# A transformer layer with 32 routed experts: slot numbers per token, one tile loop per engine, and expert weights loaded in another order

## The diff under test

VectorE computes for each token its two slot numbers (`slot_of`) over all tiles at once, and GpSimd takes 64 off them for each next tile, in one loop over tiles on GpSimd, ScalarE and VectorE in place of loops over experts and their tiles (TensorE keeps its loop over experts). The row numbers of the results are kept in `y_all`, one column a tile, in place of three buffers that they were shifted through. The first gather stands ahead of the loop and of the wait for the tile counts. Its selection comes straight from the places of expert 0, ahead of the tile counts. On TensorE a block's router runs one block earlier, and VectorE routes four blocks ahead of the last one. Set 3 of the weights is loaded between the stores of the first normed rows (its place in SBUF is freed by moving the normed rows and the routing tables), down 1 is one load, and gate 2 follows the last store of normed rows, with up 2 and down 2 behind it.

```diff
@@ -129,7 +129,7 @@
-        kv_f = ext[:, 640:1920]
+        route_f = sums_f[:, 940:2200]
...
-        place_e = rstd_row[:, 0:320].rearrange("p (e c i) -> p e c i", e=NE, c=2)
+        one_g = route_f[:, 920:940].rearrange("p (i e) -> p i e", i=NT)
+        slot_b = rstd_row[:, 0:320].rearrange("p (k i e) -> p k i e", k=2, i=NT)
+        slot_a = rstd_row[:, 320:480].rearrange("p (i e) -> p i e", i=NT)
...
-        y_new = sb("y_new", [P, 1], U32)
-        y_next = sb("y_next", [P, 1], U32)
-        y_mid = sb("y_mid", [P, 1], U32)
+        y_all = sb("y_all", [P, TILES_MAX + 4], U32)
         row_u = sb("row_u", [P, 1], U32)
-        tile_tt = sb("tile_tt", [P, 2, NT])
-        zero_nt = sb("zero_nt", [P, 2, NT])
+        step_of = sb("step_of", [P, 2, NT])
+        next_of = sb("next_of", [P, 2, NT])
...
-        hf = [reg_x[:, D * (i % 4):D * (i % 4) + D] for i in range(NT)]
+        hf = [band[:, 4096 + D * (i % 3):4096 + D * (i % 3) + D] for i in range(NT)]
...
-        place_b, place_c = [sums_f[:, 2028 + 10 * n:2038 + 10 * n].rearrange("p (c i) -> p c i", c=2) for n in range(2)]
+        slot_of, place_c = [sums_f[:, 2028 + 10 * n:2038 + 10 * n].rearrange("p (c i) -> p c i", c=2) for n in range(2)]
...
@@ -372,40 +371,37 @@
             sp.wait_ge(s["op_out"], 4)
             load_gate(0, 0)
             sp.wait_ge(s["glu_ps"], GB)
-            sp.dma_start(down_m[1][:, 0:2048], down_v[1][:, 0:2048]).then_inc(s["down_part"], 16)
+            load_down(1, 1)
             sp.wait_ge(s["op_ps"], NT)
+            sp.wait_ge(s["weighed"], GB)
+            sp.wait_ge(s["states_out"], 32)
+            sp.wait_ge(s["cache_out"], 16 * 2 * (NB + 2))
             load_up(1, 1)
+            early = [lambda: load_gate(3, 3), lambda: load_down(3, 3), lambda: load_up(3, 3)]
             for i in range(NT - 1):
                 sp.wait_ge(s["op_out"], NT + i + 1)
                 sp.dma_start(rows_of(resid_scr)[:, i], resid[:, i, :]).then_inc(s["resid_kept"], 16)
                 sp.wait_ge(s["ffn_done"], i + 1)
                 sp.dma_start(hf_rows[i], hf[i]).then_inc(s["hf_kept"], 16)
-
+                if i < 3:
+                    early[i]()
             sp.wait_ge(s["op_ps"], 2 * NT)
             load_gate(1, 1)
-            load_gate(2, 2)
             sp.wait_ge(s["op_out"], 2 * NT)
             sp.dma_start(rows_of(resid_scr)[:, NT - 1], resid[:, NT - 1, :]).then_inc(s["resid_kept"], 16)
             sp.wait_ge(s["ffn_done"], NT)
             sp.dma_start(hf_rows[NT - 1], hf[NT - 1]).then_inc(s["hf_kept"], 16)
-            sp.dma_start(down_m[1][:, 2048:4096], down_v[1][:, 2048:4096]).then_inc(down_in[1], 16)
+            sp.wait_ge(s["hf_kept"], 16 * NT)
+            load_gate(2, 2)
             sp.wait_ge(s["ffn_sq"], NT)
             sp.wait_ge(s["resid_kept"], 16 * NT)
             sp.wait_ge(s["xf_tr"], NT)
             load_up(2, 2)
             load_down(2, 2)
-            sp.wait_ge(s["hf_kept"], 16 * NT)
-            load_gate(3, 3)
-
             sp.wait_ge(s["pos_done"], 1)
-
-            sp.wait_ge(s["states_out"], 32)
-            sp.wait_ge(s["cache_out"], 16 * 2 * (NB + 2))
-            load_up(3, 3)
-            load_down(3, 3)
...
@@ -547,60 +540,49 @@
-            pool.wait_ge(s["ffn_sq"], NT)
             put_rows()
             pool.wait_ge(s["hf_kept"], 16 * NT)
+            pool.wait_ge(s["idx_ready"], 1)
+            gather()
             pool.wait_ge(s["pos_done"], 1)
-            pool.sem_inc(s["base_step"], 1)
-            with pool.Fori(0, NE) as e:
-                first, end = tiles_of(pool, e)
-                pool.wait_ge(s["base_step"], e + first + 1)
-                pool.tensor_copy(place_b, place_e[:, bass.ds(e, 1)].rearrange("p e c i -> p (e c) i"))\
-                    .then_inc(s["base_step"], 1)
-                with pool.Fori(first, end) as w:
-                    pool.wait_ge(s["base_step"], e + w + 2)
-                    pool.wait_ge(s["sel_ready"], w + 1)
-                    pool.tensor_tensor(place_c, place_b, zero_nt[:], ALU.add).then_inc(s["place_ready"], 1)
-                    pool.wait_ge(s["place_ready"], w + 1)
-                    pool.tensor_tensor(place_b, place_b, tile_tt[:], ALU.subtract).then_inc(s["base_step"], 1)
-                    pool.wait_ge(s["idx_ready"], w + 1)
-                    pool.wait_ge(s["xt_ready"], w + 1)
-                    gather()
-                    pool.wait_ge(s["y_kept"], 16 * w + 16)
-                    pool.sem_inc(s["row_asked"], 1)
-                    pool.tensor_copy(y_now[:], y_next[:]).then_inc(s["y_moved"], 1)
...
-                    pool.tensor_copy(y_mid[:], y_new[:]).then_inc(s["y_shift"], 1)
-                    pool.wait_ge(s["y_copied"], w + 2)
-                    pool.wait_ge(s["y_shift"], w + 1)
-                    put_rows()
-
-            pool.sem_inc(s["place_ready"], 2)
...
-            put_rows()
+            with pool.Fori(0, tiles) as w:
+                pool.wait_ge(s["sel_ready"], w + 3)
+                pool.sem_inc(s["row_asked"], 1)
+                pool.tensor_scalar(slot_of, slot_of, -float(TT), None, ALU.add).then_inc(s["slot_step"], 1)
+                pool.wait_ge(s["slot_step"], 5 * w + 1)
+                pool.sem_inc(s["row_asked"], 1)
+                pool.tensor_scalar(step_of[:, 0], slot_of[:, 1], 0.0, None, ALU.is_ge)
+                pool.tensor_scalar(step_of[:, 1], slot_of[:, 1], float(TT), None, ALU.is_lt).then_inc(s["slot_step"], 1)
+                pool.wait_ge(s["slot_step"], 5 * w + 2)
+                pool.sem_inc(s["row_asked"], 1)
+                pool.tensor_tensor(place_c[:, 1], step_of[:, 0], step_of[:, 1], ALU.mult)
+                pool.tensor_tensor(next_of[:, 0], slot_of[:, 1], slot_of[:, 0], ALU.subtract).then_inc(s["slot_step"], 1)
+                pool.wait_ge(s["slot_step"], 5 * w + 3)
+                pool.sem_inc(s["row_asked"], 1)
+                pool.tensor_tensor(next_of[:, 1], next_of[:, 0], place_c[:, 1], ALU.mult).then_inc(s["slot_step"], 1)
+                pool.wait_ge(s["slot_step"], 5 * w + 4)
+                pool.sem_inc(s["row_asked"], 1)
+                pool.tensor_tensor(place_c[:, 0], next_of[:, 1], slot_of[:, 0], ALU.add).then_inc(s["slot_step"], 1)
+                pool.wait_ge(s["slot_step"], 5 * w + 5)
+                pool.sem_inc(s["place_ready"], 1)
+                pool.wait_ge(s["idx_ready"], w + 2)
+                pool.wait_ge(s["xt_ready"], w + 2)
+                gather()
+                pool.wait_ge(s["y_kept"], 16 * w + 16)
+                pool.sem_inc(s["row_asked"], 1)
+                pool.tensor_copy(y_now[:], y_all[:, bass.ds(w, 1)]).then_inc(s["y_moved"], 1)
+                pool.wait_ge(s["y_moved"], w + 1)
+                pool.wait_ge(s["y_copied"], w + 2)
+                put_rows()
+
+            for n in range(2):
+                pool.wait_ge(s["y_kept"], 16 * tiles + (16 + 16 * n))
+                pool.sem_inc(s["row_asked"], 1)
+                pool.tensor_copy(y_now[:], y_all[:, bass.ds(tiles + n, 1)]).then_inc(s["y_moved"], 1)
+                pool.wait_ge(s["y_moved"], tiles + (1 + n))
+                pool.wait_ge(s["y_copied"], tiles + (2 + n))
+                put_rows()
             pool.wait_ge(s["y_kept"], 16 * tiles + 48)
             pool.sem_inc(s["rows_done"], 1)
...
@@ -931,7 +913,7 @@
-                elif i == 3:
+                elif i == NT - 1:
...
@@ -945,8 +927,8 @@
                 if i == 0:
                     pe.wait_ge(s["weighed"], GB)
                 out_project(t, 0)
-                if i >= 2:
-                    router(i - 2)
+                if i >= 1:
+                    router_turn(i - 1)
                 out_project(t, 1)
                 if t == 4:
@@ -957,9 +939,8 @@
                                         ones[:, 0:1], start=True, stop=True)
                     ins.then_inc(s["ssq_ps"], 1)
                 if i >= 1:
-                    router_turn(i - 1)
+                    router(i - 1)
             router_turn(NT - 1)
-            router(NT - 2)
             router(NT - 1)
...
@@ -988,13 +969,13 @@
                     ins = pe.transpose(xtp[:, P * c:P * c + P], xrow[:, c:512:4], ident[:])
                 ins.then_inc(s["xt_ready"], 1)
-            for t in range(2):
-                pe.wait_ge(s["sel_ready"], 2 + t)
-                if t == 1:
-                    pe.wait_ge(s["idx_ready"], 1)
-                number()
+            pe.wait_ge(s["sel_ready"], 2)
+            number()
             pe.wait_ge(s["row_in"], 16)
             turn()
+            pe.wait_ge(s["sel_ready"], 3)
+            pe.wait_ge(s["idx_ready"], 1)
+            number()
             pe.wait_ge(s["pos_done"], 1)
...
                     pe.wait_ge(down_in[e_n], loads * 16)
-                    if e_n == 1:
-                        pe.wait_ge(s["down_part"], 16)
                     pe.wait_ge(s["y_copied"], w + 3)
...
@@ -1215,7 +1194,9 @@
             for i in range(NT):
```

(168 more changed lines are left out.)

5 lines of the change are left out of this document (removed).

## The program it belongs to

```python
def _hier_moe(x, w_rg, b_rg, w_re, b_re, w_g, w_u, w_d):
    t = x.shape[0]
    lg = (x @ w_rg).astype(jnp.float32) + b_rg.astype(jnp.float32)
    pg = jax.nn.softmax(lg, axis=-1)
    _, gsel = lax.top_k(lg, 1)
    g_onehot = jax.nn.one_hot(gsel[:, 0], N_EXPERT_GROUPS, dtype=jnp.float32)
    le = ((x @ w_re).astype(jnp.float32) + b_re.astype(jnp.float32)).reshape(t, N_EXPERT_GROUPS, EXPERTS_PER_GROUP)
    le_g = jnp.einsum('tge,tg->te', le, g_onehot)
    tv, ti = lax.top_k(le_g, TOP_K)
    w = jax.nn.softmax(tv, axis=-1) * jnp.sum(pg * g_onehot, axis=-1, keepdims=True)
    eid = gsel * EXPERTS_PER_GROUP + ti
    gates = jnp.sum(jax.nn.one_hot(eid, N_EXPERTS, dtype=jnp.float32) * w[..., None], axis=1)
    y = jnp.zeros((t, D_MODEL), jnp.float32)
    for e in range(N_EXPERTS):
        h = jax.nn.silu(x @ w_g[e]) * (x @ w_u[e])
        y = y + gates[:, e:e + 1] * (h @ w_d[e]).astype(jnp.float32)
    return y.astype(x.dtype)
...
        xp = xp + mix_p
        xs = xs + mix_s
        tp = bp * lp
        hf = jnp.concatenate([_rmsnorm(xp, g_norm_ffn[l]).reshape(tp, D_MODEL),
                              _rmsnorm(xs, g_norm_ffn[l]).reshape(bs * ls, D_MODEL)], axis=0)
        f = _hier_moe(hf, w_router_group[l], b_router_group[l], w_router_expert[l], b_router_expert[l],
                      w_exp_gate[l], w_exp_up[l], w_exp_down[l])
```

## Where the time went without the edit

| | |
|---|---|
| time, median of 3 runs | 846.84 us (844.41 to 848.29) |
| profiled execution | 848.45 us, span 846.4 us |
| PE / PEld / DVE / ACT / POOL busy | 88% / 56% / 38% / 25% / 20% of the span |
| chain that ended last | PE 75%, DMA 10%, DVE 9%, ACT 3% |
| tiles | 38 (one gather, L539, for each) |
| PE idle before L1013, ended by a load of up | 11.6 us (into `slot`), 3.7 us (into `ext`), 1.1 us (into `band`); the last of them ends at 590.2 us |
| bytes moved | 255.38 MB, mean 302 GB/s |

### One profiled run, no edit

How to read it: one execution, slowest core, us unless ns; L and a number is a source line. 1 busy time by engine, 2 the same in 40 slices (tenths; PEclk the granted TensorE clock), 3 DMA queues, 4 the chain that set the end, 5 groups by cost and what they waited for, 6 DMA issues and landing times.

```text
span 846.4 us, 15194 instructions
## 1 busy us (share of the span) xinstructions
PE 747.2 (88%) x5062; PEld 478.1 (56%) x5063; DVE 320.7 (38%) x777; ACT 213.2 (25%) x448; POOL 166.8 (20%) x380
## 2 busy tenths in 40 slices
PE   4999974799999981999999969879999999999964
PEld 2555553557554561666666646446666666666631
DVE  4888769690235363222212211112222222222216
ACT  3201234411522230122222221122222222222213
POOL 2024010500002002322232221221322232223210
PEclk9999988999989985999999999999999999999997
DMA  8403062075736359999999999999999988999926
GB/s 304 152 0 116 32 79 56 2 166 158 263 108 272 126 222 395 426 426 427 426 426 427 426 429 428 427 427 427 426 427 430 427 361 357 429 425 427 396 104 286
DMA packets 47609, 255.38 MB, mean 302 GB/s; under 512 B 19642, under 2 KB 24634, under 8 KB 34112
## 3 DMA queue, kind: packets, MB, share of 16 engines
q1 hardware_dynamic: 40576, 242.86, 72.1%
q0 software_dynamic: 6240, 11.46, 3.5%
q10 hardware_dynamic: 768, 0.72, 0.2%
HBM read 241.38 MB, written 22.30 MB: 312 GB/s over the span
## 4 chain that ended last, share of the span: by engine, by line
PE 75%; DMA 10%; DVE 9%; ACT 3%; issue 2%; another core or an unknown queue 1%; POOLq 0%; SPq 0%; POOL 0%; DVEq 0%; ACTq 0%
PE pair L1013 24%; PE pair L1037 14%; PE pair L773 8%; PE pair L624 7%; DMA slot<-in_w_exp_up 6%; PE pair L1014 4%; PE pair L988 2%; PE pair L625 2%; PE pair L1026 2%; PE pair L912 1%; DMA hf_scr<-band 1%; DMA band<-in_x_t 1%; PE pair L669 1%; PE pair L688 1%
## 5 line engine op out<-in xcount | busy, mean ns | idle before, releaser
L1013 PE MATMUL pair<-slot,probs 128*64 128x256 f32 x576 | 133.4, 392 | 12.7 <-DMA slot<-in_w_exp_up 11.6
L1013 PE MATMUL pair<-band,probs 128*64 128x256 f32 x608 | 135.8, 382 | 4.8 <-DMA ext<-in_w_exp_up 3.7
L1014 PE MATMUL pair<-slot,probs 128*64 128x256 f32 x576 | 133.5, 392 | 0.0
L1715 DVE TENSOR_TENSOR ext<-iota_t,ext 128x640 bf16<-128x640 f32 x38 | 32.0, 842 | 261.2 <-POOL ext L563 255.1
L1013 PEld LDWEIGHTS pair<-slot,probs 128*64 128x64 f32 x576 | 81.3, 142 | 50.8 <-issue 27.6
L1013 PEld LDWEIGHTS pair<-band,probs 128*64 128x64 f32 x608 | 83.9, 138 | 40.9 <-issue 16.1
L624 PE MATMUL pair<-band,slot 128*128 128x512 f32 x160 | 84.1, 608 | 13.3 <-DMA slot<-in_w_in_qkv 11.0
L539 POOL DMA_INDIRECT probs<-hf_scr,row_u x38 | 40.1, 1056 | 216.7 <-DVE row_u L1727 205.5
L1014 PEld LDWEIGHTS pair<-slot,probs 128*64 128x64 f32 x576 | 81.4, 142 | 0.0
L1014 PE MATMUL pair<-band,probs 128*64 128x256 f32 x352 | 77.8, 380 | 0.0
L773 PE MATMUL pair<-slot,band 128*128 128x512 f32 x160 | 74.8, 609 | 0.9 <-DVE band L1560 0.9
(11 more groups left out here) (370 smaller groups left out, 1040.4 us busy)
## 6 DMA issues: line engine op xcount, KB each, us to landing
slot<-in_w_exp_up SPq DMA_DIRECT2D x16, 2048.0 KB, 30.2
slot<-in_w_exp_gate SPq DMA_DIRECT2D x16, 2048.0 KB, 25.6
band<-in_w_exp_gate SPq DMA_DIRECT2D x16, 2048.0 KB, 26.5
slot<-in_w_exp_down SPq DMA_DIRECT2D x15, 2048.0 KB, 31.9
band<-in_w_exp_up SPq DMA_DIRECT2D x8, 2048.0 KB, 29.2
band<-in_w_exp_down SPq DMA_DIRECT2D x8, 2048.0 KB, 29.8
ext<-in_w_exp_up SPq DMA_DIRECT2D x8, 2048.0 KB, 32.8
ext<-in_w_exp_down SPq DMA_DIRECT2D x8, 2048.0 KB, 33.8
```

Source lines behind the costliest of these rows:

```text
L1013: pe.matmul(gu[j][0:TT], lhs, gate_w[e_n][:, h, c, out], start=n == 0, stop=n == KD - 1)
L1014: ins = pe.matmul(gu[j][TT:P], lhs, up_w[e_n][:, h, c, out], start=n == 0, stop=n == KD - 1)
L1715: tt(sel, iota_t[:].unsqueeze(1).to_broadcast([P, NT, P]), place_of[:, 0].unsqueeze(2).to_broadcast([P, NT, P]), ALU.is_equal)
```

## Measured

New time over old: 1.1166, so slower.

| | before | after |
|---|---|---|
| time, median | 846.41 us (844.41 to 848.29, 4 runs) | 945.59 us (945.21 to 946.95, 4 runs) |
| ratio | | 1.1166, 95% interval 1.1118 to 1.1214 |
| profiled execution, span | 848.45, 846.4 us | 946.95, 945.0 us |
| PE / DVE / ACT / POOL busy | 88 / 38 / 25 / 20% | 83 / 33 / 22 / 21% |
| chain: PE, DMA, DVE, ACT, issue | 75, 10, 9, 3, 2% | 38, 30, 10, 7, 12% |

The account below looks back on a forecast made before the run. It took the chain to the first expert matmul, then expert loads, then TensorE at 12.2 us a tile as bounds. With 12.5 us from start and stream and 0.5 from the tail, 847 - 12.5 - 0.5 = 834 us, range 829 to 841.

Parts of the forecast that it names:

- TensorE sets the pace at 12.2 us a tile and can follow: Tile loop: TensorE bounds it after the loads; 5.5 us of start plus over 16 us of waits and clock exceed 12.5.
- The five steps that GpSimd's loop gains ahead of each gather stay hidden: GpSimd's loop: five dependent steps more ahead of each gather, expected hidden as GpSimd is busy some 3 of 12.2 us.
- The strongest way to slower: GpSimd's loop: 0.5 us of the steps showing in each of 38 tiles, 19 us, giving 853 us; slower had 0.04.
- The start comes 5.5 us sooner: Ahead of the tile loop: gather at 323, landing at 331, first expert matmul at 333.5 us where it was 339.00.
- The last router block, expected 3.5 us earlier: TensorE before the routing: two router blocks queued in 5.77 us become one, some 3.5 us sooner.
- The step from them to the gather: Row_u to first gather: written at 326.36, gather asked at 328.63; the pass through GpSimd's loop head goes away.
- The stream runs 7 us ahead by the early loads, 12.5 with the start: Expert weight loads: three matrices moved into the idle queue before 310 us; 5.5 + 7 = 12.5 us ahead, backlogged as before.
- the first reload of a gate: Weight loads: it took 11.8 us because it was queued; alone it takes 4.9 us at 427 GB/s.
- the preloads: Weight loads ahead of the first reload: they end near 332 us, not 347.
- The last normed store lands near 317 us: Store of normed rows: it took 10.98 us behind two gates; with one gate ahead it should land near 317.
- 38 tiles: Tile loop: the count of tiles by which the slower case multiplied 0.5 us to get 19 us.

## Review

### Why the prediction was wrong

The prediction gave 834 us and the kernel took 945.59. The main cause is a ring across engines that the change closed. GpSimd's loop issues one gather and one scatter a turn; with the first gather hoisted, the loop's gather is that of the next tile, and the scatter, left behind it in the program, slid one gather later. The result of a tile leaves through one buffer, `y_out`: ScalarE's copy into it waits until the scatter before has landed, and stands ahead of the next silu. The scatter now waits for a gather, the gather for row numbers, the row numbers (VectorE, in order) for the hidden product, the hidden product for silu, silu for the copy. One turn is 16.2 us on average of two in the trace (9.31 and 8.94 us of them the landing of the scatter) against 12.2 us of TensorE for a tile. With the scatter put ahead of the gather and nothing else undone the kernel took 844.39 us, 101 us less than changed by the medians (106 us by the ratios to the kernel before) and 0.87% less than before (ratio 0.9913, 0.9881 to 0.9946). With GpSimd's order left and ScalarE's copy moved behind the next silu it took 856.88 us. Two cuts at different links open it, so the ring is shown and not only argued.

Step by step:

- *TensorE sets the pace at 12.2 us a tile and can follow, so only the start and the loads move the time.* This is the step that failed. The prediction took the 12.2 us over from the kernel before and has no term for the wait of ScalarE's copy for the landing of a scatter; the order of gather and scatter in GpSimd's loop was not followed. From the first copy of a result to the last (362.74 to 912.86 us) a tile took 15.3 us on average, where it had taken 12.8 (353.14 to 815.31 us).
- *The five steps that GpSimd's loop gains ahead of each gather stay hidden, since GpSimd is busy some 3 of 12.2 us.* The steps are hidden indeed: with all five in place and the scatter ahead, a tile takes 12.2 us. But the risk was looked for here, in the work added to the loop, by the busy share. The strongest way to slower that was named, 19 us, was 0.5 us of such steps in each tile; the ring cost some 100 us, by order alone. GpSimd was busy 21% of the span and was a link of what set the pace all the same.
- *The start comes 5.5 us sooner.* It came 3.2 us sooner, which the times from the start of the execution hide (first expert matmul at 337.86 after, 339.00 before, and 331.11 to 341.24 in the four kernels of the experiments). They hide it because the stage ahead of it does not end at the same time even in kernels with the same program up to there: the first store of a residual block was issued between 268.40 and 278.53 us; why was not looked into. Counted from that store, the first expert matmul came at 65.9 us before and at 62.8 us after (62.7 to 63.1 us in all five kernels with the new start). The last router block, expected 3.5 us earlier, ended 2.2 us earlier (40.7 against 42.9 us behind that store): it waits for ScalarE's copy of its input. The routing of two blocks began 1.3 us later than the smaller one had, and the last norm and the last routing stand behind it on VectorE. So the row numbers gained no more than these 2.2 us (51.0 against 53.3). The step from them to the gather shrank from 2.3 to 1.2 us. These rows are of the kernel before, first, and of the changed kernel:

```profile
...
273.06 0.33 SPq L381 DMA_DIRECT2D resid_scr<-band  x1
...
339.00 0.66 PE L1013 MATMUL pair<-slot,probs 128*64 128x256 f32 x1 [1.17 <-DVE probs L1746]
...
```

```profile
...
275.08 0.33 SPq L384 DMA_DIRECT2D resid_scr<-band  x1
...
313.80 1.99 PE L920 MATMUL pair<-ext,probs 128*128 128x36 f32 x16 [1.10 <-ACT probs L1206]
...
326.12 0.27 DVE L1704 TENSOR_SCALAR row_u<-pair,half_of 128x1 uint32<-128x1 f32 x1
...
327.29 1.33 POOL L532 DMA_INDIRECT probs<-hf_scr,row_u  x1 [62.83 <-DVE first_i L1715]
...
337.86 0.66 PE L994 MATMUL pair<-slot,probs 128*64 128x256 f32 x1 [1.18 <-DVE probs L1735]
...
```

- *The stream runs 7 us ahead by the early loads, 12.5 with the start.* About half of it came, and it could not be seen behind the ring. With the ring open (the scatter ahead of the gather), the first reload of a gate landed 8.2 us after its issue, not 4.9, before 11.8: 3.6 us gained of some 7. It was not queued: the preloads were in by some 343 us (332 was expected), and DMA stood nearly idle until the reload was issued at 348.12 us, the load of up 0.46 us behind it. Counted from the first residual store it landed at 80.0 us, before at 86.6: the stream was 6.6 us ahead, not 12.5. The kernel gained about as much: from that store to the end 565.9 us against 573.3 in the profiled executions, 0.87% by the ratio (some 7 us), 5.2 us by the medians. With the early loads made late again the reload landed at 88.1 us, and the rest took 572.8 us from that store (849.11 us in all, ratio 0.9995, 0.9973 to 1.0016): the sooner start was still there, but without the early loads it gained nothing that can be told from noise.
- *The last normed store lands near 317 us.* It was only issued at 318.42 us, behind the longer routing, and gate 2, which waits for its landing, was issued at 322.73; the row numbers, at 326.12, came after both, so neither delayed the gather.
- *38 tiles.* The loop works off 37; the 38th gather is one past the last. It changes nothing.

The landing of the scatter is what makes the ring longer than a tile. In the loop of the changed kernel (350 to 600 us) it took 7.3 to 10.4 us (median 9.1); at the end of the kernel before, with no weights moving, 2.62 us (its chain, 795 to 846.4 us):

```profile
...
816.75 2.62 DMA y_scr<-ext,y_now
...
```

One turn of the ring that took 16.4 us had a landing of 9.3 us in it; with the quiet landing in its place it would come to 16.4 - 9.3 + 2.6 = 9.7 us, an estimate from these rows, and would have stayed under TensorE's 12.2. The Trainium skill, in "DMA: Bandwidth & Descriptors", section "Anatomy of one DMA — SWDGE (gpsimd) path", gives a DMA from GpSimd 2.0 us plus its bytes at 436 GB/s, which makes an estimate of 2.6 us for a full scatter of 256 KB and of 2.4 us for the 0.17 MB that the quiet one moved. The quiet landing is near that, 2.62 us; the loop's 9.1 us is not.

How much of the lost time is wait and how much is clock: TensorE's waits for the hidden product add up to 81.2 us, in 28 of 37 tiles, while 16.4 us of waits for loads went away. In the loop of the changed kernel (400 to 900 us) the granted clock was 0.86 to 0.97 in stretches of 50 us, before (400 to 800 us) 0.93 to 1.00 (1.0 is the 2.4 GHz level, so part of each stretch under 1.0 was at 1.2 GHz). TensorE stood idle for up to 5.2 us in a tile, ahead of turning the hidden product; the down matmuls, which follow, took 734 and 742 ns on average where they had taken 597. No experiment tells the two apart.

### What to carry to other kernels

When an operation is taken out of a loop and put ahead of it, write down for every other operation of that loop which turn's data it stands behind now: hoisting the gather slid the scatter one gather later, and an in-order engine turned that into a dependence. With a single buffer between two engines, add up the ring that frees it, through all engines in program order and with a DMA's landing as it is under load, and compare it with the tile; the busy shares did not show it here. If a change loses more than the work that it adds, look for an engine that waits for something which comes behind itself. And measure a stage from an event that both kernels have at its head: by the times from the start of the execution the start had gained 1.1 us, counted from the first residual store 3.2 us.

### What the runs showed of the hardware

A scatter from GpSimd of at most 256 KB took 9.1 us (median) to land while weights streamed, and one of 0.17 MB 2.62 us when nothing else moved; a gather took 8.1 us with loads under way (the first one of the kernel with the scatter put ahead). GpSimd's issue of a gather took 1449 ns on average in the changed kernel and 1056 ns before. With the scatter ahead but tied to the row numbers it was the scatter's issue that took 1440 ns, and the gather's 1073 ns; the cause is open. ScalarE spent 1283 ns on a table load in each of the 37 tiles, before and after; in the ring it counts, before it was hidden behind TensorE: the silu behind it still waited for TensorE in all 37 tiles, 57.5 us. The Trainium skill, in "ScalarE: Activation LUTs", section "What ACT_TABLE_LOAD costs", gives about 1283 ns for the load itself, and the trace agrees.
